# First decode's key products taken pair by pair inside the first mixer, in a two-layer hybrid attention step

## The chip, the cores and the metric

The kernel runs on one core of one Trainium2 chip. The metric is the device time of one execution in microseconds. Beside the runs there is one profiled execution, whose times are counted from the first instruction (its span is a little shorter than its device time).

## The reference

A step of a two-layer model: 1024 tokens of a fresh prompt and one new token for each of 8 sampled sequences (positions 4096), width 1024, everything in float32. Layer 0 mixes by dilated attention in three groups (window and dilation 128/1, 512/4, 2048/16), each with 16 heads of 64; the groups' outputs are merged by their softmax denominators. Layer 1 mixes by windowed attention with 2 key-value heads and sinks. Both are followed by a gated feed-forward with a short convolution. What the change touches is the samples' part of layer 0:

```python
for g, (win, dil) in enumerate(DILATED_GROUPS):        # mixer_a_sample
    buf = bufs[g]                                      # keys and values of the past, (8, 2, L, 16, 64)
    new_st = jnp.concatenate([buf[:, :, T:], jnp.stack([k[:, :, g], v[:, :, g]], axis=1)], axis=2)
    ...
    s = jnp.einsum('bthd,btkhd->bhtk', q[:, :, g], kvg[:, 0]) * SCALE     # 128 past keys and the own one
    probs, lse = masked_softmax_lse(s, valid[None, None])
    outs.append(jnp.einsum('bhtk,btkhd->bthd', probs, kvg[:, 1]))
y = merge_by_denominator(outs, lses).reshape(B, T, N_HEADS_A * HEAD_DIM) @ w_o
```

The caches, moved on by one row, are outputs too (some 170 MB of copies from memory to memory).

## The kernel before, in words

`mixer_a` (layer 0) goes through NI = 24 pairs-and-groups: `i` stands for a pair of heads (i // 3, 8 of them) and a group (i % 3). Each is four steps `u` (s = u % 4), so NU = 96 steps, with four steps ahead of them that only project. In step (i, s) each engine works on the attention of `i` (two tiles of 128 queries) and, where there is one, on the projection of `i + 1`. The order is written out by hand: each engine has a `body(u, i, s)`, and semaphores tie them together; there is no planner.

```python
SUPER = QT // 2
CHUNKS_AT = ((0, 1, 2), (3, 4), (5, 6), (7, 8))
SPLIT_AT = {0: 1, 1: 2, 3: 3}
TURNED_AT = ((0,), (1, 2), (3, 4), (5,))
```

- **Weights.** Each pair-and-group has three blocks of 512 KB (keys, queries, values; block number 3i, 3i + 1, 3i + 2). SyncE loads a block into one half of `raw` (`load_block`, L334, the DMA on L336), ScalarE casts it to its high part `w_hi` (`split_w`, L428), GpSimd subtracts to get the low part `w_lo` (L559). `w_hi` and `w_lo` have two places each. In step s = 0 the query block of i + 1 is split, in s = 1 its value block, in s = 3 the key block of i + 2; this is the first thing that ScalarE and GpSimd do in the step. Every product is three matmuls (L101 to L103): high by high, high by low, low by high.
- **TensorE's step** (`body`, L905): scores of `u`, products with the values of `u - 2`, transposition of the probabilities of `u - 1` (L875), of V in s = 0, 1 (L889), then the projection's chunks (3, 2, 2, 2 of them); chunk n waits until chunk n - 2 has been evacuated by ScalarE.
- **ScalarE's step** (L515): cast of weights, four exponentials (L452), evacuation of outputs of `u - 2` (L467), high part of probabilities of `u - 1` (L475), high part of V (L480), statistics' weights (L442), then the evacuation of the chunks (L505, L507, L513).
- **SyncE's step** (L385): two pieces of the caches' copies (L355; mostly 1 MB each, 2 MB in eight steps), the store of V (L391) in s = 0, the load of a weight block in s = 0, 1, 3, the stores of the turned keys (L382). In s = 2 of every third pair-and-group it also sends the softmax statistics of the heads before to memory and fetches them back in another layout (L305, L312 to L322: it waits for the write, then issues 14 reads).
- **VectorE**: masks (L697), low parts (L706, L711), the rotation, and the merge of the three groups (`merge_tile`, L681 and L684), whose factors TensorE spreads into `x_bank` (L833).

The samples' part stands at the end. 24 units of keys (group, sequence; 512 KB each, all heads), then 24 units of values are loaded into a ring of nine places made of `raw`, and of the buffers of split weights and turned keys as they come free (`load_unit`, L357; the DMAs on L370 and L373). Six `key_four(n)` (L929, matmul on L944) take four sequences each, on four strips of 32 columns of TensorE; numbers 0 to 3 stand between the last steps, where no projection is left, 4 and 5 behind them. Then follow the smallest score (L762), exponential (L546), normalising (L768, L769), the transposition of the probabilities (`turn_probs`, L957), six `value_four` (L975), and the choice of each head's own columns (`own_heads`, L794, and `gather_heads`, L991), while the last pair's outputs are merged; L815 adds the last term, and its result is stored (L416).

## Time and profile before

| | us |
|---|---|
| three runs | 3246.28, 3254.32, 3256.54 (median 3254.32) |
| the profiled execution, device time | 3245.24 |
| its span, first to last instruction | 3243.4 |
| TensorE busy (matmul) | 3122.2, 96% |
| TensorE weight loads | 3042.1, 94% |
| VectorE, ScalarE, GpSimd busy | 1723.4, 1590.1, 1710.6 |
| first mixer: first 128x512 value product / its last vector instruction | 1176.6 / 1215.2 |
| mean granted TensorE clock | 0.983 of full |

Matmuls are pipelined, so their busy times overlap. "Idle before, and its releaser" in square brackets behind a row is what the engine waited for, by the profile. A row of the timeline merges equal instructions that follow each other; x gives their count.

### The profile page before, as it was taken

The numbers are of one execution on the slowest core, as the hardware profiler recorded it, in microseconds if no ns is written. First come the engines' busy times: TensorE is split into PE (matmuls) and PEld (weight loads), VectorE is DVE, ScalarE is ACT, GpSimd is POOL, SyncE is SP. The second block draws the span as 40 slices with busy tenths as digits, with TensorE's granted clock in tenths as the row PEclk, the third lists the DMA queues.
The fourth block names the chain that finished last, engine by engine and source line by source line (L and its number), as shares of the span: only waits on it lengthen the run. The fifth ranks groups of instructions, "written<-read, shape, count | busy, mean of one in ns | idle before, by whom it ended". The sixth has DMA issues, their size and how long they took to land. (4 is left out here: it accounts for less than half of the span.)

```text
span 3243.4 us, 56464 instructions
## 1 busy us (share of the span) xinstructions
PE 3122.2 (96%) x21556; PEld 3042.1 (94%) x21556; DVE 1723.4 (53%) x3636; ACT 1590.1 (49%) x3330; POOL 1710.6 (53%) x1429
## 2 busy tenths in 40 slices
PE   8999999999999968999999999989889999999997
PEld 7999999999999948999999999978889999999997
DVE  4345555454655536665363366379856653532543
ACT  4565555555555514454353354357744543533542
POOL 5555555555555504665465465464246654554653
PEclk9999999999999979999999999999999999999998
DMA  5666676666667275444444444321153444544443
GB/s 208 249 232 218 227 264 217 222 247 247 231 223 275 85 288 192 130 132 133 139 130 139 138 140 146 118 62 40 34 192 124 141 127 139 157 134 139 161 149 97
DMA packets 134764, 540.92 MB, mean 167 GB/s; under 512 B 24864, under 2 KB 49232, under 8 KB 131664
## 3 DMA queue, kind: packets, MB, share of 16 engines
q1 hardware_dynamic: 133296, 535.98, 49.3%
q8 instruction: 172, 2.82, 0.4%
q10 hardware_dynamic: 784, 1.12, 0.1%
q14 instruction: 96, 0.79, 0.1%
q0 software_dynamic: 416, 0.21, 0.0%
HBM read 497.53 MB, written 216.90 MB: 220 GB/s over the span
## 5 line engine op out<-in xcount | busy, mean ns | idle before, releaser
L1276 ACT CAST w_hi<-raw 128x1024 fp32r<-128x1024 f32 (+1 forms) x459 | 471.5, 1027 | 858.3 <-PE bank L103 799.3
L101 PE MATMUL bank<-x_hi,w_hi 128*128 128x352 f32 (+1 forms) x2208 | 712.0, 322 | 7.4 <-POOL w_lo L1394 4.3
L1475 DVE TENSOR_TENSOR w_lo<-raw,w_hi 128x1024 fp32r<-128x1024 f32 (+1 forms) x229 | 320.0, 1397 | 734.9 <-ACT w_hi L1276 734.9
L102 PE MATMUL bank<-x_lo,w_hi 128*128 128x352 f32 (+1 forms) x2208 | 705.9, 320 | 0.0
L103 PE MATMUL bank<-x_hi,w_lo 128*128 128x352 f32 (+1 forms) x2208 | 702.5, 318 | 0.0
L1394 POOL TENSOR_TENSOR w_lo<-raw,w_hi 128x1024 fp32r<-128x1024 f32 (+1 forms) x230 | 547.0, 2378 | 276.2 <-ACT w_hi L1276 276.2
L101 PE MATMUL a_gemm<-x_hi,a_w_hi 128*128 128x352 f32 (+1 forms) x1728 | 561.2, 325 | 11.0 <-DVE x_lo L624 11.0
L102 PE MATMUL a_gemm<-x_lo,a_w_hi 128*128 128x352 f32 (+1 forms) x1728 | 553.9, 321 | 0.0
L103 PE MATMUL a_gemm<-x_hi,a_w_lo 128*128 128x352 f32 (+1 forms) x1728 | 551.9, 319 | 0.0
L101 PE MATMUL bank<-t_h_hi,w_hi 128*128 128x352 f32 (+1 forms) x1440 | 463.5, 322 | 9.1 <-POOL t_h_lo L1414 5.7
L103 PE MATMUL bank<-t_h_hi,w_lo 128*128 128x352 f32 (+1 forms) x1440 | 462.0, 321 | 0.0
L102 PE MATMUL bank<-t_h_lo,w_hi 128*128 128x352 f32 (+1 forms) x1440 | 459.8, 319 | 0.0
L101 PEld LDWEIGHTS bank<-x_hi,w_hi 128*128 128x128 f32 x2208 | 414.8, 188 | 10.8 <-POOL w_lo L1394 5.3
L102 PEld LDWEIGHTS bank<-x_lo,w_hi 128*128 128x128 f32 x2208 | 415.3, 188 | 1.6
L103 PEld LDWEIGHTS bank<-x_hi,w_lo 128*128 128x128 f32 x2208 | 415.0, 188 | 0.0
L101 PEld LDWEIGHTS a_gemm<-x_hi,a_w_hi 128*128 128x128 f32 x1728 | 326.2, 189 | 13.2 <-issue 9.3
L102 PEld LDWEIGHTS a_gemm<-x_lo,a_w_hi 128*128 128x128 f32 x1728 | 326.5, 189 | 0.0
L103 PEld LDWEIGHTS a_gemm<-x_hi,a_w_lo 128*128 128x128 f32 x1728 | 325.8, 189 | 0.0
L1414 POOL TENSOR_TENSOR t_h_lo<-t_acc,t_h_hi 128x352 fp32r<-128x352 f32 (+1 forms) x132 | 128.9, 977 | 333.3 <-ACT t_h_hi L1298 333.3
L101 PEld LDWEIGHTS bank<-t_h_hi,w_hi 128*128 128x128 f32 x1440 | 273.0, 190 | 11.1 <-issue 6.5
L102 PEld LDWEIGHTS bank<-t_h_lo,w_hi 128*128 128x128 f32 x1440 | 272.6, 189 | 0.6
L103 PEld LDWEIGHTS bank<-t_h_hi,w_lo 128*128 128x128 f32 x1440 | 272.6, 189 | 0.0
(291 smaller groups left out, 5564.2 us busy)
## 6 DMA issues: line engine op xcount, KB each, us to landing
raw<-w_up SPq DMA_DIRECT2D x264, 512.0 KB, 3.7
roll<-cache SPq DMA_DIRECT2D x128, 1023.5 KB
raw<-w_down SPq DMA_DIRECT2D x96, 512.0 KB, 3.5
a_raw<-w_a SPq DMA_DIRECT2D x72, 512.0 KB, 5.2
roll<-cache SPq DMA_DIRECT2D x16, 2044.0 KB
raw<-w_o SPq DMA_DIRECT2D x48, 512.0 KB, 3.7
raw<-w_down SPq DMA_DIRECT2D x48, 384.0 KB, 3.3
vT<-a_vt SPq DMA_DIRECT2D x24, 516.0 KB, 8.0
```

The lines of the kernel that those rows point to most:

```text
L101: pe.matmul(out, w_hi, x_hi, start=first, stop=False)
L102: pe.matmul(out, w_hi, x_lo, start=False, stop=False)
L103: return pe.matmul(out, w_lo, x_hi, start=False, stop=last)
L1276: act.copy(w_hi[:, b % RING, cols], raw[:, b % RING, cols]).then_inc(s_whi, 1)
L1394: pool.tensor_tensor(w_lo[:, b % RING, cols], raw[:, b % RING, cols], f32(w_hi[:, b % RING, cols]), ALU.subtract).then_inc(s_wlo[0], 1)
L1414: pool.tensor_tensor(h_lo[:, m, 0:n], acc[:, unit(c, m) % 3, 0:n], f32(h_hi[:, m, 0:n]), ALU.subtract).then_inc(s_hlo, 1)
L1475: dve.tensor_tensor(w_lo[:, b % RING, cols], raw[:, b % RING, cols], f32(w_hi[:, b % RING, cols]), ALU.subtract).then_inc(s_wlo[1], 1)
```

## The change

The samples' key products are taken pair by pair. The keys are laid out anew in memory: 24 blocks of 512 KB, one for each pair-and-group with all eight sequences, loaded into `kd` in s = 2 for the next one (`load_keys`). In s = 0 ScalarE puts the pair's queries into a small matrix `qbd` (`place_queries`), which GpSimd clears once in three; at the end of TensorE's step s = 1 `key_products` takes 16 products into `x_bank`, and in s = 2 VectorE adds them to `key_sum` (`sum_keys`). The room for this comes from `raw`, which has one place instead of two, so that the load of block b waits for the split of block b - 1 and is issued where the load of block b + 1 was. The softmax of the samples moves into the last steps (smallest in step NU - 2, normalising in NU - 1, statistics and turning in NU). The ring has eight places and holds values only; its first eight loads are issued in step NU - 4. Behind the steps stand the six value groups, and before the factors of the last merge VectorE now handles the first half's own heads.

```diff
@@ -173,7 +173,10 @@
-        raw = sb("raw", [P, 2, KT, P])
+        raw = sb("raw", [P, KT, P])
+        kd = sb("kd", [P, NS, KEYS])
+        key_sum = sb("key_sum", [P, 2, NG * (KEYS + 1)])
+        qbd = sb("qbd", [P, NS * 16 + 16])
...
@@ -235,32 +238,28 @@
-        ring = [raw[:, 0]] + [units_kv[:, k] for k in (0, 2, 1, 3, 4, 5, 6, 7)]
+        ring = [raw[:, :, :]] + [units_kv[:, k] for k in (0, 2, 1, 3, 4, 5, 6)]
-        qbd = [x.rearrange("p (b m c) -> p b m c", b=NS, m=KT) for x in (
-            cos[:, 0:NS * KT * 16], sin[:, 0:NS * KT * 16], raw[:, 1].rearrange("p a b -> p (a b)"))]
-        probs = vt[:, 0:2 * NG * (KEYS + 1)].rearrange("p (h c) -> p h c", h=2)
+        probs = key_sum[:, :, :]
-        diag = raw[:, 1].rearrange("p a b -> p (a b)")
-        key_bank, v_banks = gb, (s_bank, pt_bank)
+        diag = kd[:, :, :].rearrange("p a b -> p (a b)")
+        v_banks = (gb, s_bank)
-        units = [("k", g, b) for g in range(NG) for b in range(NS)]
-        units += [("v", g, b) for half in range(2) for g in range(NG) for b in range(4 * half, 4 * half + 4)]
-        fours = len(units) // 8
+        units = [(g, b) for half in range(2) for g in range(NG) for b in range(4 * half, 4 * half + 4)]
...
@@ -332,8 +331,13 @@
         def _(sp_e):
             def load_block(b):
-                need(sp_e, s_wlo, b - 1)
-                sp_e.dma_start(raw[:, b % 2], dram["w_a"][b].rearrange("p (k c) -> p k c", k=KT)).then_inc(w_in[b % 2], 16)
+                need(sp_e, s_wlo, b)
+                sp_e.dma_start(raw[:, :, :], dram["w_a"][b].rearrange("p (k c) -> p k c", k=KT)).then_inc(w_in, 16)
+            def load_keys(i):
+                need(sp_e, s_key, i)
+                sp_e.dma_start(kd[:, :, :], dram["k_dec0"][i].rearrange("p (b k) -> p b k", b=NS)).then_inc(k_in, 16)
...
@@ -345,7 +349,6 @@
-            load_block(2)
...
@@ -356,21 +359,20 @@
             def load_unit(i):
-                if i < RD:
-                    sem_of, count = ((s_wlo, NB - 1), (s_gemm, 3 * (NB - 1)), (s_gemm, 3 * (NB - 1)), (s_gemm, 3 * NB),
-                                     (s_gemm, 3 * NB))[i] if i < 5 else (s_scores, 4 * (NU - SUPER))
...
+                if i == 0:
+                    sp_e.wait_ge(s_wlo, NB)
+                elif i < 3:
+                    sp_e.wait_ge(s_gemm, 3 * (NB - 1))
+                elif i < 5:
+                    sp_e.wait_ge(s_gemm, 3 * NB)
+                elif i < RD:
+                    sp_e.wait_ge(s_scores, 4 * (NU - SUPER))
-                    sp_e.wait_ge(s_val, (i - RD) // 4 + 1 - fours)
-                    sp_e.dma_start(ring[slot], dram["k_dec0"][g * NS + b]).then_inc(d_in[slot], 16)
-                else:
+                    sp_e.wait_ge(s_val, (i - RD) // 4 + 1)
...
@@ -389,10 +391,13 @@
-                if s in SPLIT_AT and i + 2 < NI:
-                    load_block(3 * (i + 1) + SPLIT_AT[s] + 2)
-                if u == NU - SUPER - 1:
-                    load_unit(0)
+                if s in SPLIT_AT and 3 * (i + 1) + SPLIT_AT[s] + 1 < NB:
+                    load_block(3 * (i + 1) + SPLIT_AT[s] + 1)
+                if s == 2 and i + 1 < NI:
+                    load_keys(i + 1)
+                if u == NU - SUPER:
+                    for k in range(RD):
+                        load_unit(k)
...
@@ -402,13 +407,9 @@
             steps(body)
-            for k in range(1, RD):
-                load_unit(k)
-            for k in range(RD, len(units) // 2 + RD):
...
+            sp_e.wait_ge(s_key, NI)
-            for k in range(len(units) // 2 + RD, len(units)):
+            for k in range(RD, len(units)):
...
@@ -489,6 +491,18 @@
+            def place_queries(i):
+                m, g = pair_group(i)
+                need(act, s_key, i)
+                act.wait_ge(s_qz, m + 1)
+                act.wait_ge(s_kqhi, 6 * (i + 1))
+                for h in range(2):
+                    rows = slice(HD * h, HD * h + HD)
+                    last = act.copy(qbd[rows, 0:NS * 16].rearrange("r (b c) -> r b c", c=16)[:, :, 2 * m + h], qs[rows, g, m, :])
+                last.then_inc(s_qbd, 1)
...
@@ -536,19 +552,20 @@
+                if u == NU - 2:
+                    for half in range(2):
+                        act.wait_ge(s_dmin, half + 1)
+                        act.activation(probs[:, half, :], probs[:, half, :], ACT.Exp, scale=-1.0,
+                                       bias=nmx[:, half:half + 1], accum_out=den[:, half:half + 1]).then_inc(s_dexp, 1)
+                if u == NU:
+                    copy_stats(PAIRS)
+                    send_stats(act, PAIRS)
+                    fetch_stats(act, PAIRS, s_srin, 0)
+                    store_merged(act, PAIRS - 2)
+                    for half in range(2):
+                        act.wait_ge(s_dtr, half + 1)
+                        act.copy(pts[:, half].rearrange("p g r -> p (g r)"), gb[half][:, 0:NG * KEYS]).then_inc(s_dpts, 1)
             steps(body)
-            store_merged(act, PAIRS - 2)
-            copy_stats(PAIRS)
-            send_stats(act, PAIRS)
...
@@ -585,28 +602,18 @@
             def body(u, i, s):
+                q, g = pair_group(i)
                 if s in SPLIT_AT and 3 * (i + 1) + SPLIT_AT[s] < NB:
+                if attends(u) and s == 0 and g == 0:
+                    need(pool, s_key, i)
+                    pool.memset(qbd[:, :], 0.0).then_inc(s_qz, 1)
             steps(body)
-            pool.wait_ge(s_wlo, NB)
-            pool.memset(qbd[2], 0.0).then_inc(s_qz, 1)
-            pool.wait_ge(s_t2, 6 * NI)
...
@@ -726,6 +733,8 @@
+                if attends(u) and s == 2:
+                    sum_keys(i)
...
@@ -743,6 +752,19 @@
                 if merged(i, s):
+            def sum_keys(i):
+                g = i % NG
+                dst = key_sum[:, :, g * kc:(g + 1) * kc]
+                src = x_bank[:, 0:2 * kc].rearrange("p (h c) -> p h c", h=2)
+                dve.wait_ge(s_key, i + 1)
+                need(dve, s_sum, i + 1 - NG)
+                if i < NG:
+                    dve.tensor_copy(dst, src).then_inc(s_sum, 1)
+                else:
+                    dve.tensor_tensor(dst, src, dst, ALU.add).then_inc(s_sum, 1)
...
@@ -751,16 +773,11 @@
-            def clear_keys():
-                dve.wait_ge(s_evac, 9 * NI)
+            def smallest():
+                dve.wait_ge(s_sum, NI)
+                dve.wait_ge(s_qp, 6 * NI)
                 for half in range(2):
-                    dve.memset(key_bank[half][:, 0:NG * kc], 0.0).then_inc(s_gz, 1)
-            def smallest(half):
-                dve.wait_ge(s_dcon, 48)
...
+                    dve.tensor_reduce(nmx[:, half:half + 1], probs[:, half, :], op=ALU.min, axis=AX_X).then_inc(s_dmin, 1)
...
@@ -795,22 +814,21 @@
             def steps_and_decode(u, i, s):
-                if u == NU - SUPER:
-                    clear_keys()
+                if u == NU - 2:
+                    smallest()
+                if u == NU - 1:
+                    for half in range(2):
+                        normalise(half)
             steps(steps_and_decode)
-            for half in range(2):
-                smallest(half)
-            for half in range(2):
...
+            own_heads(0)
-            for half in range(2):
-                own_heads(half)
+            own_heads(1)
...
@@ -918,56 +940,51 @@
                     for c in CHUNKS_AT[s]:
-                elif NU - SUPER < u <= NU:
-                    key_four(u - (NU - SUPER + 1))
+                if attends(u) and s == 1:
+                    key_products(i)
                 if merged(i, s):
+                if u == NU:
+                    stats_transpose(PAIRS)
+                    turn_probs()
-            def key_four(n):
-                i, (_, g, b0) = 4 * n, units[4 * n]
-                half = b0 // 4
...
+            def key_products(i):
+                m, g = pair_group(i)
+                pe.wait_ge(s_qbd, i + 1)
+                pe.wait_ge(k_in, 16 * (i + 1))
+                need(pe, s_vlo, 2 * (i + 1))
+                for own_key in range(2):
+                    for half in range(2):
+                        for j in range(4):
+                            b, c0 = 4 * half + j, half * kc + KEYS * own_key
+                            rhs = ks[:, g, m, b:b + 1] if own_key else kd[:, b, :]
+                            last = pe.matmul(x_bank[32 * j:32 * j + 32, c0:c0 + (1 if own_key else KEYS)],
+                                             qbd[:, 16 * b:16 * b + 32], rhs, start=True, stop=True, tile_position=(0, 32 * j))
             def turn_probs():
+                pe.wait_ge(s_evac, 9 * NI)
                 for half in range(2):
+                    pe.wait_ge(s_dnorm, half + 1)
                     for g in range(NG):
-                        k = half * NG + g
-                        pe.wait_ge(s_dnorm, half + 1)
-                        need(pe, s_dpts, k - 1)
...
+                        last = pe.transpose(gb[half][:, g * KEYS:(g + 1) * KEYS], probs[:, half, g * kc:g * kc + KEYS], ident[:, :])
+                    last.then_inc(s_dtr, 1)
-                i, (_, g, b0) = 4 * n + len(units) // 2, units[4 * n + len(units) // 2]
+                i, (g, b0) = 4 * n, units[4 * n]
                 if n == 0:
-                    pe.wait_ge(s_dpts, 2 * NG)
+                    pe.wait_ge(s_dpts, 2)
+                if n == NG:
-                if n == NG:
-                    pe.wait_ge(s_ptlo, 2 * NU)
...
@@ -994,18 +1014,16 @@
             steps(body)
-            stats_transpose(PAIRS)
-            key_four(4)
-            key_four(5)
...
+            for n in range(NG):
+                value_four(n)
-            value_four(4)
-            value_four(5)
+            value_four(NG)
+            for j in range(QT):
+                if j == 4:
+                    value_four(NG + 1)
+                spread_factors(PAIRS, j)
+            value_four(NG + 2)
```

Where lines are left out above, the removed ones are those that the kernel printed before it shows (loads of key units, clearing and placing of the queries on GpSimd, the softmax behind the steps, `key_four`), or changed names of buffers. `copy_stats` gets one more wait (for the factors before), transpositions of V and statistics wait for `s_sum`, and the two small buffers `mt` and `mw` become parts of `stT` and `sr`. The casts read the whole of `raw` and wait for one semaphore.

## Rows read from the trace of the kernel before

**Rows 1.** Windows: stretch, length, PE, PEld, DVE, ACT, POOL busy (count), PEclk, DMA share, GB/s.
```profile
400.00:600.00 200.00, 198.86 (x1430) 192.84 (x1429) 105.25 (x309) 111.28 (x305) 110.49 (x94) 1.00 0.66 231
```
**Rows 2.** Timeline (start, length) of POOL, SP, ACT: splits and loads, an ordinary pair.
```profile
182.05 2.40 POOL L559 TENSOR_TENSOR a_w_lo<-a_raw,a_w_hi 128x1024 fp32r<-128x1024 f32 x1 [1.24 <-ACT a_w_hi L428]
184.48 0.35 SPq L336 DMA_DIRECT2D a_raw<-w_a  x1
190.51 1.06 ACT L428 CAST a_w_hi<-a_raw 128x1024 fp32r<-128x1024 f32 x1
194.07 0.35 SPq L336 DMA_DIRECT2D a_raw<-w_a  x1
204.53 1.05 ACT L428 CAST a_w_hi<-a_raw 128x1024 fp32r<-128x1024 f32 x1
```
**Rows 3.** Landings of tile a_raw: loads issued at 184.48, 194.07, 517.50, 232.48, 1021.84.
```profile
DMA to landing us min/median/max: 5.2/5.2/5.2
...
DMA to landing us min/median/max: 5.8/5.8/5.8
...
DMA to landing us min/median/max: 15.5/15.5/15.5
...
DMA to landing us min/median/max: 8.2/8.2/8.2
...
DMA to landing us min/median/max: 15.6/15.6/15.6
```
**Rows 4.** Timeline of SP and ACT around the slowest load.
```profile
517.50 0.59 SPq L336 DMA_DIRECT2D a_raw<-w_a  x1
...
516.07 1.06 ACT L428 CAST a_w_hi<-a_raw 128x1024 fp32r<-128x1024 f32 x1
...
524.17 0.42 ACT L505 COPY a_ev<-a_gemm 128x352 f32<-128x352 f32 x1
527.28 0.45 ACT L505 COPY a_ev<-a_gemm 128x352 f32<-128x352 f32 x1 [2.69 <-PE a_gemm L103]
```
**Rows 5.** Timeline of SP and ACT: two more late loads, each with its cast.
```profile
232.48 0.58 SPq L336 DMA_DIRECT2D a_raw<-w_a  x1
236.61 1.06 ACT L428 CAST a_w_hi<-a_raw 128x1024 fp32r<-128x1024 f32 x1
...
1021.84 0.35 SPq L336 DMA_DIRECT2D a_raw<-w_a  x1
1028.23 1.06 ACT L428 CAST a_w_hi<-a_raw 128x1024 fp32r<-128x1024 f32 x1
```
**Rows 6.** Windows of the mixer's end, columns as in rows 1.
```profile
1132.00:1134.50 2.50, 2.50 (x131) 2.48 (x132) 1.45 (x3) 1.53 (x4) 0.00 (x0) 1.00 0.98 302
...
1163.60:1168.10 4.50, 0.00 (x0) 0.00 (x0) 0.56 (x1) 0.00 (x0) 0.43 (x1) 0.75 1.02 410
1168.10:1176.60 8.50, 6.14 (x134) 4.74 (x135) 3.77 (x16) 2.78 (x10) 3.63 (x7) 0.50 0.88 297
```
**Rows 7.** Timeline of the mixer's end, from the last statistics to the last addition.
```profile
1157.28 0.27 PE L824 MATMUL a_vT_factors<-a_ident,a_st 128*96 128x128 f32 x1
...
1167.41 0.32 ACTq L312 DMA_DIRECT2D a_sr<-st_scr  x1
...
1176.61 1.07 PE L975 MATMUL a_scores<-a_units_kv,a_sp 128*32 128x512 f32 x3 [0.55 <-ACT a_sp L551]
...
1182.30 0.56 DVE L681 TENSOR_TENSOR a_fbm<-a_vT_factors,a_o 128x384 f32<-128x384 f32 x1 [0.59 <-PE a_vT_factors L833]
1182.90 0.60 DVE L684 TENSOR_REDUCE a_o<-a_fbm 128x128 f32<-128x384 f32 x1
1183.54 3.30 PE L975 MATMUL a_scores<-a_units_kv,a_sp 128*32 128x512 f32 x16
...
1211.90 1.29 DVE L794 TENSOR_TENSOR a_sin<-a_probsT,a_raw 128x512 f32<-128x512 f32 x2 [9.28 <-PE a_probsT L975]
...
1215.23 0.23 DVE L815 TENSOR_TENSOR a_sp<-a_pv,a_sp 128x64 f32<-128x64 f32 x1 [2.04 <-PE a_pv L991]
```

More of the change, by code:

```diff
@@ L526, in body @@
                     high_v(u, i, s)
+                if attends(u) and s == 0:
+                    place_queries(i)
                 if stats_due(i, s):
@@ L811, in _ @@
             own_values()
-            for half in range(2):
-                own_heads(half)
+            own_heads(1)
             dve.wait_ge(s_dfin, 2)
@@ L927, in arrived @@
                     pe.wait_ge(d_in[(i + j) % RD], 16 * ((i + j) // RD + 1))
-            def key_four(n):
-                i, (_, g, b0) = 4 * n, units[4 * n]
-                half = b0 // 4
-                if n == 0:
-                    pe.wait_ge(s_qbd, 1)
-                if n < 2:
-                    pe.wait_ge(s_gz, n + 1)
-                arrived(i)
-                cols = [(m, own_key) for own_key in range(2) for m in range(KT)]
-                for m, own_key in cols:
-                    for j in range(4):
-                        c0 = g * kc + KEYS * own_key
-                        rhs = ks[:, g, m, b0 + j:b0 + j + 1] if own_key else ring[(i + j) % RD][:, m, :]
-                        last = pe.matmul(key_bank[half][32 * j:32 * j + 16, c0:c0 + (1 if own_key else KEYS)],
-                                         qbd[g][:, b0 + j, m, :], rhs, start=(m == 0), stop=(m == KT - 1),
-                                         tile_position=(0, 32 * j))
+            def key_products(i):
[10 more added lines that the diff above has]
+                                             qbd[:, 16 * b:16 * b + 32], rhs, start=True, stop=True, tile_position=(0, 32 * j))
@@ L988, in gather_heads @@
                 pe.wait_ge(s_dom, half + 1)
+                if half == 0:
+                    pe.wait_ge(s_oev, NU)
                 dst = pv_bank[:, 0:PAIRS * NS].rearrange("p (m s) -> p m s", s=NS)
```

84 lines of the change are left out of this document (27 added, 57 removed).

## The prediction

> **What bounds the kernel now.** I read the windows first. Between 400 and 600 us, in the course of the first mixer, TensorE is busy 198.9 us of 200 at the full granted clock, while VectorE, ScalarE and GpSimd are each near 105 to 110 us [rows 1]. So there every microsecond of new TensorE work is paid in full, and work for the other engines is free as long as no one of them comes late. The DMA engines are busy 0.66 of the time, mostly with the copies of the caches. That is the cover in which loads are hidden, and it is also what makes a load slow to land.
>
> Then I read the end of the mixer, from 1122 us, where the last projection is done, to the last vector instruction at 1215.23 us [rows 7]. There TensorE waits for loads and for chains of small steps. This is where the change wants to gain: 93 us, of which 768 small matmuls (six groups of 128), their 24 loads of 512 KB and a softmax stand in line before the first value product. Last I read the queue of SyncE and the splits of the weights (L336, L428, L559), since the change takes half of the buffer `raw` away.
>
> **The loads of the weights, the largest term.** Before, block b+1 is loaded when block b-1 has been split, into the other half of `raw`. After, the load of block b waits for the split of block b-1, so it is issued at the very place and moment at which the load of block b+1 was issued before. So the rows of before tell when a load of after lands: take the load issued in a step, and compare its landing with the ScalarE cast one block earlier than the one it served. An ordinary pair: the low part of block 12 starts on GpSimd at 182.05 us, takes 2.40 us, the load goes out at 184.48 and lands 5.2 us later, at 189.7; the cast of block 13 began at 190.51 [rows 2, 3]. 0.8 us are left. Of the 23 loads of this kind (query block, issued in step 3, wanted in step 0 of the next pair) 11 are in time like this and five come 0.5 to 0.8 us late, which is hidden. The value block of that pair goes out at 194.07, lands 5.8 us later and is wanted at 204.53: 4.7 us left [rows 2, 3]. Key blocks have three steps and are never late.
>
> Seven query blocks are late. Where the statistics of the heads before are sent (every third pair), SyncE is held up in step 2 by their write and the 14 reads that follow, and only then reaches the copies and the load. The worst: the load goes out at 517.50 behind 4 MB of copies and lands after 15.5 us, at 533.0, and ScalarE wanted to begin the cast at 516.07: 16.9 us late [rows 3, 4]. The first of the other five of this kind was issued at 232.48, landed at 240.7 and was wanted at 236.61, 4.1 us late; the four after it, read in the same way, are 5.0, 6.4, 5.5 and 5.3 us late. One more stands behind 2 MB pieces: issued 1021.84, landed 1037.4, wanted 1028.23, 9.2 us late [rows 3, 5].
>
> What is queued behind the late cast: ScalarE runs in order, so exponentials, probabilities and the evacuation of the first key chunk come later by as much. TensorE needs that evacuation before the third chunk of the step. In before it ended at 524.6 us, and the third chunk could start at 527.2 (ScalarE waited 2.69 us for the second chunk's end) [rows 4]. So 2.6 us of lateness are free and the rest stops TensorE: 1.5 + 2.4 + 14.3 + 3.8 + 2.9 + 2.7 + 6.6 = **34 us**. Bounds: 18 if the loads land 2 us sooner each and the last one has more slack, 50 if the added key loads (12.6 MB in 1100 us, half a megabyte more in each pair) and the value block behind it each add 2 us. I take the middle, as the rows are of the same loads at the same times. After such a stop the clock is lower for a while: the stretch from 1163.6 without a matmul is followed by one at a granted 0.50, that is 1.2 GHz [rows 6]. Only the long stop is of this sort; I add 3 us (0 to 8).
>
> At the start of the kernel the load of block 1 now waits for the first split (about 8 us), and goes out beside the last two parts of x, which were issued then anyway: 0, at worst 1.5 us.
>
> **The key products.** Each pair now ends its step 1 with 16 calls, which the trace counts as 32 matmuls. In the nearest stretch 131 matmuls, nearly all of one group of key products, half with 128 columns and half with one, took 2.50 us at the full clock [rows 6]: 19 ns each, 0.61 us for 32. 23 pairs lie in the full part: **14 us**. Bounds 10 (half of the filling hidden) and 20 (0.25 us for each change of kind). They wait for the low part of V, the queries' placing and the keys' load, all finished long before the chunks of that step end.
> The Trainium skill (TensorE: Matmul & The Clock Gate, Part 1) says that matmuls never start less than about 25 ns apart, however small. By that rule 32 would take 0.8 us and the sum would be 4 us more; the row has 19 ns for matmuls on four strips of columns, and it decides.
> The other added steps cost nothing: two ScalarE copies of the queries in step 0 lie in a wait of 2.6 us, one VectorE addition in step 2 lies on an engine that is half idle, one memset in three pairs lies on GpSimd, and the key load of step 2 (0.5 us on SyncE, three steps ahead of its use) is out before the statistics are. If that cover goes they cost 1 us a pair at most.
>
> **The end.** Four groups of key products between the last steps go. The steps then wait for their own chain: products, mask, exponentials, evacuation, low parts. Some 5 us from one step to the next, 6 to 8 with the merge and the softmax on VectorE. I put the transposition of the last statistics at 1152 in place of 1157.28 us: 5 us gained (2 to 9). From there to the first value product before 19.3 us pass [rows 7]: two more groups of keys that wait for their loads (4.5 us without a matmul alone, [rows 6]), softmax, turning. After, only this is left in front: ScalarE sends the statistics, waits for them, issues seven reads, and then copies the turned probabilities, on which the first value product waits. Before, the reads began at 1167.41, ten microseconds behind the transposition, under loads at 0.88 of the DMA time; with an empty queue I estimate 2 us, 3 for the issues and 1.3 for copies, so 6.3 us: the values start near 1158.3, 18 us earlier. But from there on it becomes longer. Before it took 38.6 us, with the last units already streaming in behind the keys. After: two groups of values 6.6 us (16 matmuls took 3.30); the third must wait some 4.5 us, since its ring places are only asked for when the first is done; 3.3; spreading and first gathering 5; the fourth 3.3; now eight merges of 1.2 us, 9.6 in all (their factors, 6.4 us, run beside the gathering and the fourth group), with the fifth group 3.3 between them; the sixth 3.3; heads 1.3; gathering 2.9 (the last took 2.0 at the full clock) and 0.3 [rows 7]. That is 43 us. The end comes at about 1201.7 in place of 1215.4: **14 us gained** (5 to 21). What is late next is the value units and the factors, one behind the other.
>
> **The sum.** 34 + 3 + 14 - 14 = +37 us. The profiled execution took 3245.24 us (span 3243.4), so 3282; the median of the runs shown, 3254.32, is 9 us above that execution, and as runs are compared by medians I give 3291. A difference of 0.3% (10 us) is about what a measurement of this kernel can tell from none.
>
> **The rivals.** (a) The late loads don't stop TensorE: then 14 - 14 = 0, 3254 us, the same. This would be so if a load alone in `raw` landed within 5 us even between copies; two such cases, at 5.2 and 5.8 us, are in the rows of landings, the other three aren't [rows 3]. It decides where the lateness is under 2.6 us. With the best bound of the end (21) and of the key products (10) it ends at 3243, faster. (b) The value blocks stop it too: they are issued only when the late query block is split, so each of the seven is late by the same amount against a step that has waited 2.6 us less. With 3 us for each of seven: 3312. Against it: they had 5 us left in ordinary pairs. (c) The change doesn't do what it says, the keys' work ends up behind the steps anyhow, because a wait for the key load holds TensorE in each pair: 1 us each would give 3314. The load has some 35 us, against the 15.6 us of the slowest seen.
>
> **How the numbers follow.** The forecast has 0.62, (a) 0.18 (0.12 of it the same, 0.06 faster), (b) 0.13, (c) 0.03, and 0.04 for an end that gains so much more that it comes out the same or faster. Slower by over 0.3% is then 0.79, the same 0.14, faster 0.07. The forecast's own range, 3270 to 3315, is from its bounds; I reach down to 3257 for milder stops and up to 3322 for (b).
>
> **What would show it.** Right: ScalarE's casts of the weights wait for their load in six or seven places, longest near 516 us, and TensorE has gaps in step 0 that add up to some 30 us, with a lower clock behind the longest; the mixer's last vector instruction is some 35 us later than before, though the stretch from the last projection chunk to it is 14 us shorter. Wrong: casts that wait nowhere for over 3 us; key products of over 1 us a pair; an end that is not shorter at all.

## The result and the profile after

The changed kernel takes 3294.05 us (median of 4 runs, 3289.17 to 3297.34), the kernel before 3251.78 us (4 runs, 3246.28 to 3256.54): ratio 1.0130, 95% interval 1.0118 to 1.0142, 42 us slower. In the profiled executions the mixer's last vector instruction moved from 1215.23 [rows 7] to 1261.21 us, 46 us later. The span grew by 52 us, from 3243.4 to 3295.6; the other 6 us lie behind the mixer.

**The course of the mixer.** Windows of the kernel after: stretch, length, busy time of PE, PEld, DVE, ACT and POOL (count), granted clock, DMA share, GB/s. The first answers to [rows 1].

```profile
400.00:600.00 200.00, 183.43 (x1398) 177.82 (x1398) 102.46 (x287) 102.69 (x280) 100.19 (x84) 0.94 0.64 219
550.00:553.00 3.00, 0.00 (x0) 0.00 (x0) 0.00 (x0) 1.08 (x2) 0.00 (x0) 0.50 1.17 387
553.00:556.00 3.00, 0.00 (x0) 0.00 (x0) 0.00 (x0) 2.96 (x12) 2.35 (x1) 0.50 0.44 179
556.00:560.00 4.00, 0.00 (x0) 0.00 (x0) 3.40 (x8) 1.73 (x6) 0.00 (x0) 0.50 0.46 131
```

TensorE was busy 198.9 of 200 us before and is busy 183.4 after, and from 550 to 560 us it runs no matmul. Timeline of SyncE, ScalarE and TensorE around that stop, each line with start and length (the load and the cast answer to [rows 4]):

```profile
522.69 0.34 SPq L304 DMA_DIRECT2D st_scr<-a_stT  x1
530.31 0.32 SPq L311 DMA_DIRECT2D a_sr<-st_scr  x1
...
535.23 1.15 SPq L358 DMA_DIRECT2D roll<-cache  x2
536.43 0.58 SPq L335 DMA_DIRECT2D a_raw<-w_a  x1
...
551.92 1.04 ACT L429 CAST a_w_hi<-a_raw 128x1024 fp32r<-128x1024 f32 x1 [16.98 <-DMA a_raw<-w_a]
...
559.93 0.77 ACT L519 COPY a_ev<-a_gemm 128x352 f32<-128x352 f32 x2
...
560.41 0.64 PE L101 MATMUL a_gemm<-x_hi,a_w_hi 128*128 128x328 f32 x1 [14.46 <-ACT a_ev L519]
```

Read it from the top (of the 14 reads only the first is shown). SyncE writes the sums at 522.69, stands until the write has landed, issues the 14 reads, then two large copies, and only then the query block's load. The load lands after 15.5 us, the very time of its counterpart before [rows 3]. ScalarE waits 16.98 us for it. Behind that cast, in ScalarE's order, stands the evacuation of the first key chunk, and on that evacuation TensorE waits 14.46 us. The same pair of rows, a cast that waits for its load and a TensorE that waits for the evacuation, is found seven times. Here are two others, the first and the last (loads of [rows 5]):

```profile
245.48 1.05 ACT L429 CAST a_w_hi<-a_raw 128x1024 fp32r<-128x1024 f32 x1 [4.49 <-DMA a_raw<-w_a]
...
254.00 0.42 PE L101 MATMUL a_gemm<-x_hi,a_w_hi 128*128 128x328 f32 x1 [2.00 <-ACT a_ev L519]
...
1091.64 1.05 ACT L429 CAST a_w_hi<-a_raw 128x1024 fp32r<-128x1024 f32 x1 [8.88 <-DMA a_raw<-w_a]
...
1097.51 0.64 PE L101 MATMUL a_gemm<-x_hi,a_w_hi 128*128 128x328 f32 x1 [4.70 <-ACT a_ev L519]
```

The waits between 60 and 1160 us in sum (engine, line, what for: us, times, longest). Of the nine casts that waited, seven are query blocks followed by a stop; the other two waited 1.57 and 0.53 us and stopped nothing.

```profile
ACT a_w_hi L429 <- DMA a_raw<-w_a: 56.9, 9, 17.0
PE a_gemm L101 <- ACT a_ev L519: 35.6, 7, 14.5
```

**The clock behind the stops.** The first 6 us of each restart, with an ordinary stretch last (windows, columns as above):

```profile
254.00:260.00 6.00, 6.00 (x34) 5.80 (x36) 1.31 (x3) 1.52 (x3) 3.02 (x3) 0.72 0.91 363
402.10:408.10 6.00, 5.99 (x22) 5.99 (x23) 1.32 (x3) 1.11 (x2) 3.00 (x3) 0.52 0.61 207
560.40:566.40 6.00, 5.99 (x26) 5.79 (x28) 1.32 (x3) 1.10 (x2) 2.99 (x3) 0.62 0.38 115
707.70:713.70 6.00, 5.95 (x34) 5.75 (x36) 1.32 (x3) 1.59 (x4) 3.01 (x3) 0.72 0.61 205
853.10:859.10 6.00, 5.99 (x47) 5.66 (x47) 2.41 (x10) 3.15 (x8) 3.58 (x4) 1.00 0.16 52
998.00:1004.00 6.00, 6.00 (x36) 5.80 (x36) 1.27 (x2) 1.59 (x4) 2.99 (x3) 0.72 0.61 205
1097.50:1103.50 6.00, 5.99 (x36) 5.79 (x36) 1.32 (x3) 1.71 (x4) 2.98 (x3) 0.72 0.50 167
184.00:190.00 6.00, 6.00 (x48) 5.93 (x48) 4.09 (x13) 4.70 (x14) 4.60 (x4) 1.00 0.99 356
```

"Busy" is 6.00 everywhere; the count and the clock tell the difference. At the full clock 48 matmuls fit, behind six of the seven stops 22 to 36, at a granted mean of 0.52 to 0.72, so part of the time at 1.2 GHz. The shortfalls of the seven rows add to 101 matmuls, at 8 per us **12.6 us** of work done late.

**The key products** (timeline, of the last pair): sixteen matmuls of 128 columns and, behind them, as many of one column.

```profile
1195.45 0.65 PE L966 MATMUL a_vT_factors<-a_kd,a_qbd 128*32 128x128 f32 x16 [3.71 <-DVE a_v_lo L718]
1195.89 0.31 PE L966 MATMUL a_vT_factors<-a_ks,a_qbd 128*32 128x1 f32 x16
```

In each of the 24 pairs the 32 starts lie within 0.573 us (31 steps, 18.5 ns on average), and the next matmul starts 0.67 us after the first of them. The wait of 3.71 us for the low part of V is found in the last pair alone, where no projection stands in front.

**The end.** From the last V chunk's evacuation to the last vector instruction, timeline (answers to [rows 7]):

```profile
1183.86 0.17 ACT L525 COPY a_vt<-a_gemm 128x8 f32<-128x8 f32 x1 [3.14 <-PE a_gemm L103]
...
1214.93 0.32 ACTq L311 DMA_DIRECT2D a_sr<-st_scr  x1
...
1219.28 1.03 PE L992 MATMUL a_gemm<-a_raw,a_units_kv 128*32 128x512 f32 x1 [4.83 <-ACT a_units_kv L567]
...
1230.59 1.03 PE L992 MATMUL a_gemm<-a_raw,a_units_kv 128*32 128x512 f32 x1 [5.50 <-DMA a_units_kv<-cache]
...
1234.28 1.29 DVE L813 TENSOR_TENSOR a_cos<-a_gemm,a_kd 128x512 f32<-128x512 f32 x2 [19.72 <-PE a_gemm L992]
...
1241.97 0.44 PE L853 MATMUL a_vT_factors<-a_f_both,a_sel 128*128 128x384 f32 x1 [0.91 <-DVE a_f_both L678]
...
1259.22 1.95 PE L1011 MATMUL a_pv<-a_rot,a_sin 128*128 128x4 f32 x16 [1.46 <-DVE a_sin L813]
...
1261.21 0.22 DVE L833 TENSOR_TENSOR a_units_kv<-a_pv,a_vt 128x64 f32<-128x64 f32 x1 [2.04 <-PE a_pv L1011]
```

This stretch takes 77.35 us. Before it took 93.6 (the same evacuation began at 1121.63), so the end did become 16 us shorter. But VectorE stands idle 19.72 us in it, in front of the samples' own heads, while the differences of the sums, the factors and the eight merges stand behind them in its order.

### The profile page after: what moved, and what is told of

It reads as the page before. It is cut to its first block and busy times, and to the rows that moved or that the text cites. A ratio compares the mean times of both kernels' runs of the same rounds, so it can differ in the third digit from the quotient of the medians.

```text
span 3295.6 us, 56616 instructions
## 1 busy us (share of the span) xinstructions
PE 3138.4 (95%) x21556; PEld 3055.3 (93%) x21556; DVE 1740.0 (53%) x3658; ACT 1599.5 (49%) x3374; POOL 1710.5 (52%) x1428
## 5 line engine op out<-in xcount | busy, mean ns | idle before, releaser
L101 PE MATMUL a_gemm<-x_hi,a_w_hi 128*128 128x352 f32 (+1 forms) x1728 | 567.7, 329 | 46.5 <-ACT a_ev L519 35.6
L576 POOL TENSOR_TENSOR a_w_lo<-a_raw,a_w_hi 128x1024 fp32r<-128x1024 f32 x72 | 172.7, 2398 | 233.7 <-ACT a_w_hi L429 233.0
```

Source lines behind the costliest of these rows:

```text
L101: pe.matmul(out, w_hi, x_hi, start=first, stop=False)
L576: pool.tensor_tensor(w_lo[:, b % 2], raw[:, :, :], f32(w_hi[:, b % 2]), ALU.subtract).then_inc(s_wlo, 1)
```

## The experiments

All were run beside the kernel before on the same chip; each ratio is to it, with its 95% interval. The median of the kernel before was 3255.5 us beside runs 1 to 4, 3253.8 beside 5 to 8, 3253.2 beside 9 and 10, 3251.8 beside 11 and 3255.0 beside 12, so where groups are compared, the ratios are the safer guide (0.001 is 3.3 us). To see in one place where time comes in, here is how much later the casts of some weight blocks begin than in the kernel before (us, worked out from the starts of the 72 casts in the one trace of each kernel; "last" is block 71; the rows are the change and runs 1, 2, 4 and 11):

```
block             15    18    33    36    51    54    66    69   last
after            4.3   7.3  18.8  33.7  41.9  45.6  54.4  62.1   61.6
one place only  -0.1   2.1   7.8  23.7  28.5  32.3  36.9  43.8   43.8
reads behind     2.9   1.3   5.7  13.7  17.5  17.6  20.9  30.1   30.0
reads, copies    0.8   3.5  10.2  14.0  22.9  23.0  27.6  27.9   27.2
last version     2.8   0.9   5.2   9.6  12.0  12.7  16.0  17.5   16.8
```

**1. One place for the weights, in the kernel before.** All loads into `raw[:, 0]`, each waiting for the split of the block before and issued one place later; the rest of the kernel unchanged (shown is the load; the cast, the subtraction and the wait of the first key unit at the end follow it).

```
-                need(sp_e, s_wlo, b - 1)
-                sp_e.dma_start(raw[:, b % 2], ...).then_inc(w_in[b % 2], 16)
+                need(sp_e, s_wlo, b)
+                sp_e.dma_start(raw[:, 0], ...).then_inc(w_in[0], 16)
```

> The kernel before with one change alone: the weight blocks use one place of raw (block b is loaded when block b-1 is split), no key work moved. Theory (late query blocks stop TensorE): the whole loss of the body is here, seven stops of 2 to 14.5 us (35.6 us) and some 10 us at a lower clock behind them, so 3251.8 + 46 = about 3298 us, 3290 to 3304. Rival (the key work itself costs it: products, their loads in the queue and their steps): no stop above 1 us, 3250 to 3260 us.

3293.07 us, ratio 1.0116 (1.0099 to 1.0133). This is within what was expected. The loss of the second half of `raw` alone costs nearly all that the change costs, because in the change the key products' price and the end's gain cancel. Its waits:

```profile
ACT a_w_hi L427 <- DMA a_raw<-w_a: 56.0, 12, 17.1
PE a_gemm L101 <- ACT a_ev L504: 32.3, 7, 14.6
```

Seven stops again, 32.3 us, and at the last block a delay of 43.8 us: 11.5 us more than the stops themselves. Behind all seven the granted clock of the first 6 us was low here (0.53 to 0.72).

**2. The reads of the sums behind the load** (in the changed kernel). The write stays in step 2, the 14 reads go to step 3 behind the load.

```
                     load_block(3 * (i + 1) + SPLIT_AT[s] + 1)
+                if s == 3 and stats_due(i, 2):
+                    fetch_stats(sp_e, stats_due(i, 2), s_srin, 0, 1)
...
-                    fetch_stats(sp_e, stats_due(i, s), s_srin, 0, 1)
```

> The changed kernel, with the 14 reads of the statistics moved from step 2 to step 3, behind the load of the query block. Theory: five of the seven late loads are late because SyncE is held up by these reads; four of them go out 3 us sooner and stop TensorE by 1 us or not at all, the long one goes out 8 us sooner but still stands behind 8 MB of copies and stops it by 5 to 10 us; the seventh (near 1090 us) stays. About 3294 - 22 = 3272 us, 3262 to 3280. Rival (only the copies in the same queue count, the time of issue does not): 3288 to 3296 us.

3264.83 us, 1.0025 (1.0015 to 1.0034): 29 us back by the medians, 34 by the ratios, more than expected. Five of the seven stops are gone (13.3 us in 2 stops are left), and the clock's loss with them. The two left are blocks 34 and 67, whose loads stand next behind a pair of copies in the queue.

**3 and 4. The copies behind the loads**, in steps 0, 1 and 3, without and with the edit of run 2:

```
                 if attends(u):
-                    roll(u)
+                    if s == 2:
+                        roll(u)
...
                     load_block(3 * (i + 1) + SPLIT_AT[s] + 1)
+                if attends(u) and s != 2:
+                    roll(u)
```

> The changed kernel, with the cache copies of steps 0, 1 and 3 issued behind the weight load of the step instead of ahead of it. Theory: the load lands in 3.5 to 5 us instead of 8 to 16, so of the seven stops one of 3 to 6 us is left (the one where the statistics hold SyncE up longest), and 3294 - 40 = about 3254 us, 3248 to 3262. Rival (the hold-up by the statistics alone counts): six stops remain, 3280 us or more.

> The changed kernel with both: reads of the statistics behind the load in step 3, copies behind the loads. Theory: no stop above 1 us is left and the clock stays up; 3294 - 46 = about 3248 us, 3243 to 3254, that is the time before or a little under it. Rival (the key work costs the rest): 3265 us or more.

3264.79 us (1.0031, 1.0020 to 1.0043) and 3266.39 us (1.0040, 1.0026 to 1.0055). Both were expected near 3250 us, and both miss by over 10. Moving the reads alone (run 2) or the copies alone (run 3) gives 29 us by the medians, and both together give no more. 3265 us or more is what the rival of run 4 named, but not for its reason: the key work is all there in run 12 too, which is level with the kernel before, since the end's gain pays for it. In run 4 no cast waits for over 0.4 us, but TensorE has three stops of other kinds (waits of TensorE, 60 to 1120 us, and of GpSimd and ScalarE, 60 to 1160 us):

```profile
PE a_gemm L101 <- ACT a_ev L523: 3.8, 1, 3.8
PE a_vT_factors L857 <- DVE a_fbm L692: 3.6, 1, 3.6
PE a_pv L101 <- DVE a_pt_lo L717: 3.1, 1, 3.1
...
POOL a_qp L591 <- DMA kT<-a_qp: 57.0, 15, 9.6
ACT a_o L473 <- DMA o_scr<-a_o: 17.3, 6, 8.8
```

GpSimd waits 57.0 us for the stores of turned keys (2.6 us after the change), ScalarE 17.3 us for the store of merged rows (3.3 us). The copies that were pushed behind a load stand ahead of those stores in the same step. Two of the three stops, at 277.89 and 806.56 us, stand close behind such waits (GpSimd's of 7.0 us, over at 274.13, and ScalarE's of 8.8 us, over at 804.33), and run 3 has both too (2.6 and 3.5 us). The third, 3.8 us at 540.13, has another cause: there VectorE waits 6.3 us for the sums themselves (L659), whose reads were moved behind the load; run 11 below shows the rows. In both moves the queue's place has only been given to another who needs it.

**5. Every key product twice.**

```
-                for own_key in range(2):
+                for own_key in (0, 0, 1, 1):
```

> The changed kernel with every key product of the first mixer done twice (the second pass writes the same sums over again). Theory (the key products are bare TensorE time, 0.69 us for a pair's sixteen in the profile after): 23 or 24 times 0.69 = 16 us more than the changed kernel's 3294, so 3310 (3306 to 3315). Rival (they lie beside waits that TensorE has anyway, and the 16 us between the casts of the two traces come from something else in the mixer's steps): under 3 us more, 3292 to 3298.

3315.47 us, 1.0193 (1.0177 to 1.0209): 21 us more by the medians, just over the upper edge, 17.4 us by the spans. An ordinary pair grows by 0.6 us once more, so 14 to 15 us are the products themselves, and the rest is in the stops, which grew to 38.4 us. The key products are bare TensorE time; the rival is refuted.

**6. The keys loaded once.** The 23 later loads are left out, and the key products wait for the first alone, so the samples' scores are computed from the first pair's keys and are not the right ones.

```
-                if s == 2 and i + 1 < NI:
+                if s == 2 and i == -1:
                     load_keys(i + 1)
...
-                pe.wait_ge(k_in, 16 * (i + 1))
+                pe.wait_ge(k_in, 16)
```

> The changed kernel with the keys of the first pair loaded and the 23 key loads after it left out, so that the later key products take the first pair's keys (the samples' scores are computed from other keys; the number of products stays). Theory (the late loads are late because of the copies and the reads of the sums ahead of them, not because of the key loads): no more than 4 us faster, 3290 to 3296. Rival (the key loads' own 512 KB a pair push the weights' loads back): at least 8 us faster, 3286 or less, with fewer than seven casts that wait for their load.

3291.93 us, 1.0116 (1.0100 to 1.0132). The seven stops are there (31.9 us for 35.6), 2 us are gained by the medians and 4.6 by the ratios, most of it the 3.7 us by which the stops are shorter. The added key loads are not what makes the weights late.

**7. The end reordered.**

```
             own_probs()
-            own_heads(0)
             differences(PAIRS)
             factors(PAIRS)
             for j in range(QT):
+                if j == 4:
+                    own_heads(0)
                 merge_tile(PAIRS, j)
```

and on TensorE: value groups 0 and 1, spreading of tiles 0 to 3, groups 2 and 3, `spread_own`, tile 4, first gathering, tile 5, group 4, tiles 6 and 7, group 5, last gathering.

> The changed kernel with another order at the mixer's end: VectorE merges its first four tiles ahead of the samples' own heads, TensorE spreads the first four tiles between the second and the third group of value products. Theory (in the profile after, VectorE stands idle 19.72 us at 1234.28 and TensorE waits 5.50 us for a value unit, so work that waits for neither can fill both): 5 to 8 us faster than the changed kernel, 3287 (3284 to 3291). Rival (the end is set by the landing of the value units and the last gather, whatever stands between): within 2 us of 3294.

3292.95 us, 1.0119 (1.0102 to 1.0137): 1 us by the medians, 3.6 by the ratios, with intervals that overlap: less than the 5 to 8 expected, and the time decides nothing. In the trace the end did shorten, from 77.35 to 74.1 us (1186.30 to 1260.42), and the mixer had reached it 2.5 us later (37.5 us of stops). Runs 10 to 12 show what it is worth without the stops.

**8. Only the copies of each pair's first step behind the load**, with the reads behind.

```
+                    if s > 0:
+                        roll(u)
...
+                if attends(u) and s == 0:
+                    roll(u)
```

> The changed kernel with the reads of the sums behind the load, as before, and of the copies only those of each pair's first step behind the query block's load; the copies of the other steps stay ahead. In the trace with the reads alone moved, two query blocks still come late (34 and 67, jumps of 10.2 and 9.9 us in the casts' delay, and 14 us left over beside the key products' 16); in the one with all copies moved no cast waits, but three stops of 3.1 to 3.8 us came where V, the turned keys or the merged rows were stored behind the copies. Theory (each move cures the loads that it passes and delays the stores that it is put ahead of, and the first step's copies are the two that matter): 14 us below the 3265 of the two, so 3251 (3247 to 3256), with no cast waiting over 3 us. Rival (moving the first step's copies alone brings the three stops back): 3260 or more.

3273.78 us, 1.0062 (1.0044 to 1.0079): 9 us worse than run 2 (12 by the ratios). I had taken the wrong step. The load issued in step 0 is the value block's, and the query block's goes out in step 3. So the two late blocks stayed late (15.1 us in 2 stops), and two new stops came, 3.1 and 2.3 us, with GpSimd waiting up to 9.0 us for a key store and ScalarE 8.9 us for the merged rows. A useful miss: two of the three stops of runs 3 and 4 are back at their places with step 0's copies alone, which stand ahead of step 0's and step 1's stores.

**9. Only the copies of each pair's last step behind the load**, reads behind. As run 8, with `s < 3` and `s == 3`.

> The changed kernel with the reads of the sums behind the load, as before, and of the copies only those of each pair's last step behind the load: that is the step which issues the query block's load (the run before moved those of the first step, which pass another block's load, and left blocks 34 and 67 as late as they were). Theory: the two jumps left in the trace with the reads alone moved (10.2 and 9.9 us, 14 us net) go, and since no store of V, turned keys or merged rows follows in that step, the three stops of the trace with all copies moved do not come: 14 us below 3265, so 3251 (3246 to 3256), about equal to the kernel before. Rival (the copies pushed back delay the first store of the next step all the same): 3259 or more, with a stop of over 2 us that is not a wait for the weights.

3259.41 us, 1.0019 (1.0009 to 1.0028), 5 us better than run 2 (2 by the ratios); the theory wanted 14. Blocks 34 and 67 are in time, but the rival's mark is there twice. One stop of 2.7 us, at 535.68, stands behind late sums, as in run 4. One of 2.5 us, at 812.12, waits for GpSimd, which had waited 4.0 us for a key store 16 us before; that this wait reached so far is argued from the order of its work, not shown. And one cast waits 4.5 us that never had. It is seen in run 10.

**10. Run 9 with the end reordered as in run 7.**

> As the run before it, with the other order at the mixer's end as well. There that order was worth 3.2 us in the profiled execution (from the last V copy to VectorE's last instruction 74.05 us in place of 77.3), less than the 5 to 8 expected. Theory (parts add up): 3 us below the run before it, 3248 (3243 to 3254). Rival (at the end it is the value units' landing that binds, so that nothing is left where the mixer ends earlier): equal to the run before it within 1 us.

3254.55 us, 0.9999 (0.9988 to 1.0010), 4.9 us below run 9 (6.5 by the ratios). The two ran beside each other on one chip, and of their 10 and 11 executions only the slowest of run 10 (3256.52) is above the fastest of run 9 (3256.21): here the time does show what the end's order is worth. The end takes 75.1 us and 79.2 in run 9. Its timeline shows the new late block (SyncE, then ScalarE):

```profile
758.22 2.85 SPq L358 DMA_DIRECT2D roll<-cache  x4
764.32 0.35 SPq L394 DMA_DIRECT2D vT<-a_vt  x1
767.73 0.33 SPq L335 DMA_DIRECT2D a_raw<-w_a  x1
...
783.09 1.05 ACT L433 CAST a_w_hi<-a_raw 128x1024 fp32r<-128x1024 f32 x1 [4.63 <-DMA a_raw<-w_a]
```

The copies pushed behind step 3's load meet those of step 0: four in a row ahead of block 50's load.

**11. Only two copies behind their load.** As run 10, with the condition narrowed to the two loads that were late:

```
-                    if s < 3:
+                    if s < 3 or i not in (9, 20):
                         roll(u)
...
-                if attends(u) and s == 3:
+                if attends(u) and s == 3 and i in (9, 20):
                     roll(u)
```

> As the run before it (reads of the sums behind the load, other order at the end), but of the copies only those of two steps stay behind the load: the last steps of pairs 9 and 20, whose loads (blocks 34 and 67) were the two late ones; all other copies go back ahead. In the run before, the copies of pair 15's two steps ran together at 758.22 (four in a row) ahead of block 50's load, whose cast waited 4.63 us and never had in the trace of the changed kernel. Theory: that stop goes and none comes in its place, 4 to 5 us below the 3254.5 of the run before, so 3250 (3246 to 3254), 3 us below the kernel before (0.999). Rival (the stop only changes its place, since the same bytes go through the queue): 3253 to 3256.

3245.24 us (12 runs, 3238.07 to 3250.43), ratio **0.9980** (0.9972 to 0.9989): faster than both kernels, and a little more than expected. The only stop left in the course of the mixer (waits of TensorE, 60 to 1110 us), and its rows (timeline of VectorE, ScalarE, TensorE):

```profile
PE a_gemm L101 <- ACT a_ev L523: 3.4, 1, 3.4
```
```profile
533.22 0.37 DVE L659 TENSOR_TENSOR a_stT<-a_sr 16x128 f32<-16x128 f32 x1 [5.93 <-DMA a_sr<-st_scr]
...
534.93 0.52 ACT L448 ACTIVATE a_sr<-a_dd 16x384 f32<-16x384 f32 x1 [8.29 <-DVE a_dd L662]
...
535.84 0.64 PE L101 MATMUL a_gemm<-x_hi,a_w_hi 128*128 128x328 f32 x1 [3.41 <-ACT a_ev L523]
```

No weight is late here. VectorE waits for the sums, whose reads now go out behind the load and, in this place, behind two copies; ScalarE's weights of the statistics (L448) wait for VectorE, and the evacuation stands behind them in ScalarE's order. In the changed kernel ScalarE's longest wait of this kind was 2.3 us. So the move of the reads has a price too, paid once in the mixer, and it was not tried to take it back.

The load of block 34 in this kernel and in run 2, where it stood behind the two copies (issued some 4 us before it), by its time to landing:

```profile
L335 SPq DMA_DIRECT2D a_raw<-w_a x1: 340/340/340, 514.0 to 514.0; - x1
DMA to landing us min/median/max: 4.2/4.2/4.2
```
```profile
L335 SPq DMA_DIRECT2D a_raw<-w_a x1: 346/346/346, 514.5 to 514.5; - x1
DMA to landing us min/median/max: 17.5/17.5/17.5
```

**12. Run 11 with the change's own end.**

> As the run before it, but with the changed kernel's own order at the mixer's end (so only SyncE's order differs from the changed kernel). It separates what the order of SyncE gives back from what the end gives. Theory (the two add up; with the end's order alone 3.2 us came in the profiled execution, between the two runs of 3259.4 and 3254.6 it was 4.9): 3 to 5 us above the run before it, 3249 (3246 to 3252), a ratio of 0.998 to 1.0 to the kernel before, since the key products' 16 us and the end's 16 us cancel. Rival (the gain over the kernel before came from the order of SyncE alone): 3245 like the run before it.

3251.87 us, 0.9991 (0.9982 to 1.0001), 6.6 us above run 11 by the medians, 3.6 by the ratios, whose intervals just overlap. So SyncE's order alone gives back all of the change's 42 us (the interval just includes 1), and what is gained on top is the end's order, by this pair of runs and, more safely, by runs 9 and 10. How much is less sure: the end takes 79.0 us here and 70.6 in run 11, but the same order took 75.1 in run 10 and 74.1 in run 7, and in the course of the mixer run 11's trace is 3.3 us behind this one. Part of that gain lies behind the mixer. The twenty microseconds from the last vector instruction, in halves, for this kernel and then for run 11 (windows):

```profile
1214.80:1224.80 10.00, 6.17 (x29) 6.20 (x30) 0.22 (x1) 1.02 (x2) 0.31 (x3) 0.66 0.57 172
1224.80:1234.80 10.00, 7.07 (x35) 6.81 (x34) 6.01 (x5) 6.05 (x8) 5.16 (x2) 0.83 0.83 264
```
```profile
1209.66:1219.66 10.00, 6.16 (x28) 6.19 (x29) 0.31 (x2) 1.78 (x2) 1.08 (x4) 0.63 0.56 176
1219.66:1229.66 10.00, 8.02 (x51) 7.76 (x50) 8.11 (x8) 5.50 (x6) 4.34 (x2) 1.00 0.80 270
```

In the second half the next stage's first matmuls run at a granted 0.83 here (35 of them) and at 1.00 there (51). That is 16 matmuls, 2 us. The halves differ from run to run, but over the twenty microseconds all traces agree: the granted mean is 0.74 to 0.76 in the nine with the change's own end, 0.80 to 0.81 in the three with the other order (runs 7, 10, 11), and 0.83 and 0.81 in the kernel before and in run 1. From the last vector instruction to the end of the span the nine take 2031.9 to 2034.4 us (the change 2034.3), the three 2029.4 to 2029.9, the kernel before 2028.2 and run 1 2030.4. This is part of the 6 us by which the change lost time behind the mixer; the rest stays open, and so does which part of the end's order keeps the clock.

## Why the prediction was right, step by step

The forecast was 3291 us, slower; 3294 was measured, and the sign came for the reason given. That the number came so close is in part luck (see the sum). By its terms:

- **Which loads come late.** Right: the seven query blocks named. Predicted lateness 4.1, 5.0, 16.9, 6.4, 5.5, 5.3 and 9.2 us; the casts waited 4.49, 6.68, 16.98, 6.58, 5.09, 6.11 and 8.88. The load of block b after stands where the load of block b+1 stood before, so the trace of before held the answer. The forecast did not read the value blocks in the same way: two of them, 17 and 35, would come out 4.6 and 5.7 us late. Their users had been held up by the query block ahead of them, and the casts waited 1.57 us and not at all.
- **The stops of TensorE.** Predicted 34 us, measured 35.6. Single ones were off in both directions (4.70 for 6.6 in the last, 4.18 for 2.4 in the second). Run 1 shows that the one place for weights is their cause (32.3 us, without key products), run 6 that the key loads aren't, runs 2 and 11 that the reads and two pairs of copies ahead of the loads are.
- **The clock.** This term was mis-sized. "Only the long stop is of this sort" was the step that failed: behind six of the seven stops, those of 2.0 us too, the granted clock was 0.52 to 0.72 for 6 us. 3 us were predicted. By the windows it was 12.6; what is left of 61.6 us at the last block after 35.6 of stops and 23 times 0.69 of key products is 10; run 1 gives 11.5.
- **The key products.** 14 us predicted at 0.61 us a pair. A pair's row is 0.65 us, and between stops the casts of a pair move by 0.69: 16 us. Run 5 confirms it by doubling. The starts lie 18.5 ns apart on average, so the 19 ns row held. By the rule of the Trainium skill (TensorE: Matmul & The Clock Gate, Part 1), starts never less than about 25 ns apart, 0.8 us a pair were the estimate; the measurement decides against it for these matmuls on four strips.
- **The other added steps** cost nothing that can be seen: run 12 is level with the kernel before though they are all in it, beside the key products and the end's gain, which cancel.
- **The end.** 14 us gained were predicted, 16.2 measured, and the parts held too: the transposition of the last statistics stands 28.0 us behind the last V evacuation (1211.90 us) where it stood 35.7 behind it [rows 7], 7.6 us gained for 5; from there to the first value product 7.4 us for 6.3; from there to the last vector instruction 41.9 for 43. What was overlooked is the idle VectorE, 19.72 us, with all the merges standing behind its next instruction, which runs 10 and 11 turned into a gain.
- **The sum.** In the mixer 35.6 + 10 + 16 - 16 = 46 us, as measured there; the forecast had 37. The median of before lies 6.5 us above its profiled execution and that of after 3 us below its own, so the medians differ by 42 only. For the profiled execution the forecast said 3282 us, and that execution took 3297.34: 15 us more. 9 of them are the mixer's, 7 to 10 of these in the clock term; 6 lie behind the mixer, for which the sum had no term. The medians hid nearly all of it, and that is luck. Nor is the range, 3270 to 3315, what the bounds add up to: 7 us to 73 us more than 3254.32 are 3261 to 3327.
- **Rivals.** (a) fell: loads that land late do stop TensorE, in all seven places. (b) fell: a value block's cast waited in one place, 1.57 us at 261.51, and none stopped TensorE. (c) fell: no key product waited for its keys in the course of the mixer.

## What to carry to other kernels

When a buffer's second half is taken for something else, read its price from the old trace: give each load the issue time of its successor's old place, add its old time to landing, and compare with its user. Then look at the queue before you give the buffer back. Here the order of a few issues on one queue, moved for exactly the loads that were late, returned all of the 42 us, while the same move made everywhere only passed the lateness on to the stores. And in a kernel that keeps TensorE fully busy, count the low clock behind a stop of 2 us or more too: here it was 1.5 to 3.3 us of work behind six stops of seven, and nothing behind the seventh.

## What the runs showed of the hardware beyond what was expected

- Stops of 2.00, 3.61 and 4.08 us were followed by 6 us at a mean granted clock of 0.72; one of 4.18 us by 0.52; one of 2.59 us by 1.00. In run 1 stops of 1.95 and 2.28 us were followed by 0.72, in run 6 stops of 2.47 and 2.93 us by 1.00. The length of the stop alone doesn't order them, and what does stays open.
- A 512 KB load issued just ahead of a pair of copies from memory to memory, 2 MB each, landed in 4.2 us; the same load behind them in 17.5 us.
- The end's order went with the granted clock of the next stage's first 20 us (0.74 to 0.76 in nine traces, 0.80 to 0.81 in three), worth some 2 us outside the part that was edited.
